# Recurrent stage of a hybrid decoder step: weight stream and scan in two passes instead of one interleaved loop per group

### What does this kernel compute?

```python
Acs = jnp.cumsum(dt * A.reshape(G, R), axis=2)
seg = Acs[:, :, :, None] - Acs[:, :, None, :]
decay = jnp.exp(jnp.where(tri[None, None, :, :, None, None], seg, -jnp.inf))
cb = jnp.einsum('bclgn,bcsgn->bclsg', Cm, Bm)
m = cb[..., None] * decay * dt[:, :, None]
y_diag = jnp.einsum('bclsgr,bcsgrp->bclgrp', m, x)
decay_end = jnp.exp(Acs[:, :, -1:] - Acs)
states = jnp.einsum('bclgn,bclgrp->bcgrpn', Bm, x * (decay_end * dt)[..., None])
# over chunks: s_in is the state carried in; s = s * exp(Acs[last]) + states
y_off = jnp.einsum('bclgn,bcgrpn->bclgrp', Cm, s_in) * jnp.exp(Acs)[..., None]
y = y_diag + y_off + d_skip * x
y = y * silu(z)
y = y * rsqrt(mean(y * y over a group's 512 channels) + eps) * norm_g
```

### What was edited?

`ssm` becomes two passes. `stream` projects all of z, x, B and C that is left in the order of the weights, 102 units of 8 products with 344 columns moving, four PSUM banks in turn; z is now made with features on partitions, and the sample rows' z is in the same units. SiLU(z) and the convolved x, B and C are stored to DRAM (`s_z`, `s_post`). The sample rows' steps run beside the stream. `scan` then takes 32 steps, chunk by chunk with the four groups of each, and loads each step's pieces from DRAM four steps ahead. The log of the decay is a product of float32r operands (cumulated sums, split in two parts, and a mask). The skip term, the diagonal part and the carried part are summed in one PSUM bank with features on partitions, so y is not turned afterwards; the square sums go through GpSimd and TensorE, and the root is exp(-0.5 ln). The input of the state (`xw`) is `xdt` times the end decay, one product on GpSimd; `xd` and the mask `seg` are no longer made there. The removed side is the code above; the added side, cut to its core:

```diff
+        blocks = [("z", 0, j) for j in range(4)]
+        for g in range(1, GROUPS):
+            blocks += [("x", g, f) for f in range(FBS)] + [("z", g, j) for j in range(4)]
+        NU = TC * len(blocks)
...
-                    pe.wait_ge(pre_done, u - 1)
-                w = slab_of(K, slab(g, f // 2))
+            def unit(u):
+                i, c = u // TC, u % TC
+                n = first + i // 2
+                if u % (2 * TC) == 0:
+                    pe.wait_ge(*ring_landed(K, n))
+                if u >= 4:
+                    kind, before = blocks[(u - 4) // TC][0], (u - 4) // TC
+                    pe.wait_ge(*((z_done if kind == "z" else pre_done), TC * nth(kind, before) + (u - 4) % TC + 1))
+                w = slab_of(K, n)
                 for k in range(KB):
-                    a = mm(ps[:, 6 + u % 2, 0:CW], w[:, k, P * (f % 2):P * (f % 2) + P],
-                           hT[:, k, CW * c:CW * c + CW], start=(k == 0), stop=(k == KB - 1))
+                    a = mm(ps[:, u % 4, 0:CW], w[:, k, P * (i % 2):P * (i % 2) + P], hT[:, k, CW * c:CW * c + CW],
+                           start=(k == 0), stop=(k == KB - 1))
                 a.then_inc(gemm, 1)
...
+            for c in range(TT):
+                a = mm(ps[0:HEADS, 4 + c // 4, P * (c % 4):P * (c % 4) + P], S.dta[:, c, :], K.le[:], start=True, stop=True)
+            a.then_inc(acs_ps, 1)
+            for u in range(NU + 4):
+                if u < NU:
+                    unit(u)
+                for g in range(GROUPS):
+                    if u == raw_at[g]:
+                        raw_rows(g)
+                    for q in range(2):
+                        if u == spread_at[g][q]:
+                            spread(g, q)
+                    if u == sum_at[g]:
+                        sum_sample_squares(g)
...
+            def silu(q):
+                act.wait_ge(conv_done, q + 1)
+                a.activation(post[:, q % NPOST, :], post[:, q % NPOST, :], ACT.Silu).then_inc(post_done, 1)
+                act.wait_ge(post_done, q + 1)
+                act.dma_start(A["s_post"][q], post[:, q % NPOST, :]).then_inc(post_out[q % NPOST], 16)
...
+                a.activation(zb[:, b % 2, CW * c:CW * c + w], ps[:, u % 4, 0:w], ACT.Silu).then_inc(z_done, 1)
+                if c == TC - 1:
+                    act.wait_ge(z_done, TC * (b + 1))
+                    act.dma_start(A["s_z"][b], zb[:, b % 2, :]).then_inc(z_out[b % 2], 16)
...
+            for n in range(N):
+                c, g = at(n)
+                cols = slice(P * c, P * c + P)
+                if n >= NIN:
+                    sp.wait_ge(skip_ps, n - NIN + 1)
+                sp.dma_start(post[:, n % NIN], A["s_post"].rearrange("f p n -> p f n")[:, FBS * g:FBS * g + FBS, cols])\
+                    .then_inc(post_in[n % NIN], 16)
+                if n >= NIN:
+                    sp.wait_ge(ygated, n - NIN + 1)
+                sp.dma_start(z[:, n % NIN], A["s_z"].rearrange("f p n -> p f n")[:, 4 * g:4 * g + 4, cols])\
+                    .then_inc(z_in[n % NIN], 16)
+                if n >= NIN + 2:
+                    store(n - NIN - 2)
...
+            def decay_state(n):
...
+                sh = by_head(state[:, g])
+                v.tensor_tensor(sh, sh, head_cols(S.c_dec, n), ALU.mult).then_inc(s_scaled, 1)
...
+            def weigh(n):
...
+                v.tensor_tensor(by_head(xw[:, n % 2]), by_head(xdt[:, n % 2]), head_cols(S.d_end, n), ALU.mult).then_inc(xw_done, 1)
...
+            def fold(n):
...
+                sq = ysq[:, n % 2]
+                v.tensor_tensor(sq[:, 0:2 * P], sq[:, 0:2 * P], sq[:, 2 * P:4 * P], ALU.add).then_inc(yfolded, 1)
...
+                pool.dma_start(S.segm[2 * GH:2 * GH + 2, n % NIN].rearrange("t (h l) -> t h l", l=P),
+                               A["s_acs"][:, GH * g:GH * g + GH, P * c:P * c + P]).then_inc(seg_in[n % NIN], 16)
...
+            weigh(0)
+            for n in range(N + 1):
+                if n + 1 < N:
+                    weigh(n + 1)
+                if GROUPS <= n < N:
+                    decay_state(n)
+                if n:
+                    fold(n - 1)
+                if n + NIN - 1 < N and n:
+                    load_sums(n + NIN - 1)
...
+            def front(n):
...
+                for j in range(4):
+                    t = tr(ps[:, XT, P * j:P * j + P], x[:, j], K.ident[:])
...
+                tr(ps[:, CB_B, BT], x[:, 4], K.ident[:])
+                mm(ps[:, CB_B, CB], x[:, 4], x[:, 5], start=True, stop=True).then_inc(cb_ps, 1)
...
+                for half in range(2):
+                    mm(ps[:, SEG + half, :], S.segw[:, g, c, :], S.segm[:, n % NIN, 4 * P * half:4 * P * half + 4 * P],
+                       start=True, stop=False)
+                    t = mm(ps[:, SEG + half, :], later[:], ident4[:].rearrange("p h l -> p (h l)"), start=False, stop=True)
...
+            def skip(n):
...
+                for j in range(4):
+                    t = mm(ps[:, Y_T + n % 2, P * j:P * j + P], skip_diag[:, 4 * g + j], post[:, n % NIN, j],
...
+            def carried(n):
...
+                mm(ps[:, OFF_Y, :], post[:, n % NIN, 5], state[:, g], start=True, stop=True).then_inc(yo_ps, 1)
...
+            def diagonal(n):
...
+                for r in range(GH):
+                    lanes = slice(HD * (r % 2), HD * (r % 2) + HD)
+                    t = mm(ps[lanes, Y_T + n % 2, P * (r // 2):P * (r // 2) + P], xdt[:, n % 2, HD * r:HD * r + HD],
+                           m[:, n % 2, r, :], start=False, stop=(c == 0 and r >= GH - 2))
...
+            def add_carried(n):
...
+                for j in range(4):
+                    t = mm(ps[:, Y_T + n % 2, P * j:P * j + P], yoff[:, n % 2, P * j:P * j + P], K.ident[:],
+                           start=False, stop=(j == 3))
...
+            def new_state(n):
...
+                mm(ps[:, SUM, :], cb_b[:, n % 2, BT], xw[:, n % 2, :], start=True, stop=True).then_inc(sp_ps, 1)
...
+            def sum_squares(n):
...
+                for j in range(2):
+                    t = mm(ps[:, CB_B, SQ], K.ones[:], ysq[:, n % 2, P * j:P * j + P], start=(j == 0), stop=(j == 1))
...
+            front(0)
+            for n in range(N + 1):
+                if GROUPS <= n < N:
+                    carried(n)
+                if n < N:
+                    skip(n)
+                if n + 1 < N:
+                    front(n + 1)
+                if n < N:
+                    diagonal(n)
+                    new_state(n)
+                if n:
+                    sum_squares(n - 1)
+                if GROUPS <= n < N:
+                    add_carried(n)
...
+                a.copy(cb_b[:, n % 2, :], ps[:, CB_B, 0:2 * P]).then_inc(cb_done, 1)
...
+                both = ps[:, SEG:SEG + 2, :].rearrange("p a n -> p (a n)")
+                a.activation(both, both, ACT.Exp).then_inc(m_exp, 1)
...
+                a.activation(ysq[:, n % 2], yT[:, n % NOUT].rearrange("p k n -> p (k n)"), ACT.Square)\
...
+                a.activation(logs[:, n % 2], ps[:, CB_B, SQ], ACT.Ln, bias=eps[:, 0:1], scale=1.0 / GW).then_inc(ylog, 1)
...
+                a.activation(spreads[:, n % 2], logs[:, n % 2], ACT.Exp, scale=-0.5).then_inc(yinv, 1)
...
+            for n in range(N + 1):
+                if n >= 2:
+                    root(n - 2)
+                if n:
+                    square(n - 1)
+                if n + 1 < N:
+                    keep_b(n + 1)
+                    decay(n + 1)
...
+                v.tensor_tensor(yT[:, n % NOUT], ps[:, Y_T + n % 2, :].rearrange("p (k n) -> p k n", k=4), z[:, n % NIN],
+                                ALU.mult).then_inc(ygated, 1)
...
+                v.tensor_tensor(by_head(yoff[:, n % 2]), by_head(ps[:, OFF_Y, :]), head_cols(S.e_acs, n), ALU.mult)\
...
+                v.tensor_tensor(by_head(xdt[:, n % 2]), by_head(ps[:, XT, :]), head_cols(S.dt, n), ALU.mult).then_inc(xdt_done, 1)
...
+                v.tensor_tensor(m[:, n % 2], ps[:, SEG:SEG + 2, :].rearrange("p a (h l) -> p (a h) l", l=P),
+                                cb_b[:, n % 2, CB].unsqueeze(1).to_broadcast([P, GH, P]), ALU.mult).then_inc(m_done, 1)
...
+                for j in range(4):
+                    k = 136 + 4 * g + j
+                    v.scalar_tensor_tensor(yT[:, n % NOUT, j], yT[:, n % NOUT, j], K.vecs[:, k:k + 1], s, ALU.mult, ALU.mult)\
+                        .then_inc(ynormed, 1)
...
+                    v.tensor_tensor(state[:, g], state[:, g], ps[:, SUM, :], ALU.add).then_inc(s_done, 1)
...
+            for n in range(N + 2):
+                if 1 <= n <= N:
+                    gate(n - 1)
+                if GROUPS <= n < N:
+                    scale_carried(n)
+                if n + 1 < N:
+                    prepare(n + 1)
+                if n >= 2:
+                    divide(n - 2)
+                if n < N:
+                    advance(n)
+                if n + 1 < N:
+                    mask(n + 1)
...
```

(221 more changed lines are left out.)

517 lines of the change are left out of this document (243 added, 274 removed).

### What did one profiled run look like?

How to read it: one execution, slowest core, us unless ns; L and a number is a source line. 1 busy time by engine, 2 the same in 40 slices (tenths; PEclk the granted TensorE clock), 3 DMA queues, 4 the chain that set the end, 5 groups by cost and what they waited for, 6 DMA issues and landing times. The chain is left out here.

```text
span 3216.7 us, 39531 instructions
## 1 busy us (share of the span) xinstructions
PE 2922.9 (91%) x15831; PEld 2373.2 (74%) x15831; DVE 1607.0 (50%) x2872; ACT 716.8 (22%) x1459; POOL 720.1 (22%) x439
## 2 busy tenths in 40 slices
PE   7999999989976879999999965999879999999997
PEld 5887566657864656775766844999869898898986
DVE  3323699435542446636456463254563444445455
ACT  3122211046741114324334252000030000000001
POOL 0000600032200122222132243232232232232320
PEclk9999999979985789999999987999989999999999
DMA  6110254300012220121210105322201111111111
GB/s 203 56 40 27 84 157 150 119 30 1 2 59 86 70 80 27 44 79 43 67 56 30 50 17 184 110 88 92 100 27 53 40 53 40 40 53 40 40 40 53
DMA packets 220322, 211.57 MB, mean 66 GB/s; under 512 B 15273, under 2 KB 201505, under 8 KB 219954
## 3 DMA queue, kind: packets, MB, share of 16 engines
q1 hardware_dynamic: 194412, 158.14, 16.1%
q10 hardware_dynamic: 20944, 34.86, 3.1%
q0 software_dynamic: 4784, 16.05, 1.3%
HBM read 165.32 MB, written 43.83 MB: 65 GB/s over the span
## 5 line engine op out<-in xcount | busy, mean ns | idle before, releaser
L2064 PE MATMUL ps<-h_lo,w_hi 128*128 128x344 f32 x1504 | 483.2, 321 | 38.6 <-DVE h_lo L2172 31.8
L2065 PE MATMUL ps<-h_hi,w_hi 128*128 128x344 f32 x1504 | 481.9, 320 | 0.0
L2066 PE MATMUL ps<-h_hi,w_lo 128*128 128x344 f32 x1504 | 481.8, 320 | 0.0
L2064 PEld LDWEIGHTS ps<-h_lo,w_hi 128*128 128x128 f32 x1504 | 284.5, 189 | 40.3 <-issue 35.5
L2046 POOL CAST w_hi<-w_raw 128x2048 fp32r<-128x2048 f32 (+1 forms) x50 | 97.2, 1944 | 836.0 <-PE ps L2066 801.3
L2065 PEld LDWEIGHTS ps<-h_hi,w_hi 128*128 128x128 f32 x1504 | 284.1, 189 | 0.2
L2066 PEld LDWEIGHTS ps<-h_hi,w_lo 128*128 128x128 f32 x1504 | 284.3, 189 | 0.0
L1526 PE MATMUL ps<-hT,ring 128*128 128x344 f32 x864 | 263.3, 460 | 0.0
L1605 PE MATMUL ps<-ring,hT 128*128 128x256 f32 x1024 | 237.8, 394 | 7.8 <-PEq L1176 6.8
L465 PE MATMUL ps<-ring,hT 128*128 128x256 f32 (+3 forms) x1152 | 238.0, 369 | 5.9 <-PEq L119 5.9
L2048 POOL TENSOR_TENSOR w_lo<-w_raw,w_hi 128x2048 fp32r<-128x2048 f32 (+1 forms) x50 | 233.7, 4675 | 4.0
(11 more groups left out here) (398 smaller groups left out, 5018.8 us busy)
## 6 DMA issues: line engine op xcount, KB each, us to landing
ring<-in_w_ada SPq DMA_DIRECT2D x24, 1024.0 KB, 7.5
ring<-in_w_in SPq DMA_DIRECT2D x23, 1024.0 KB, 5.2
w_raw<-in_w_ffn_in SPq DMA_DIRECT2D x44, 512.0 KB, 5.0
ring<-in_w_in SPq DMA_DIRECT2D x24, 512.0 KB, 8.3
w_raw<-in_w_ffn_out SPq DMA_DIRECT2D x10, 1024.0 KB, 5.0
s_sig<-sig ACTq DMA_DIRECT2D x16, 516.0 KB, 6.8
x<-s_sig ACTq DMA_DIRECT2D x16, 516.0 KB, 3.3
stt<-in_state_ssm SPq DMA_DIRECT2D x32, 256.0 KB, 3.6
```

Of the source, the lines that this page charges most:

```text
L2064: nc.tensor.matmul(out, ah, bl, start=(i == 0), stop=False)
L2065: nc.tensor.matmul(out, ah, bh, start=False, stop=False)
L2066: mm = nc.tensor.matmul(out, al, bh, start=False, stop=(i == len(terms) - 1))
```

### How long did it take before?

| what | value |
| --- | --- |
| median of 3 runs | 3225.16 us (3214.72 to 3228.82) |
| the profiled execution, time and span | 3218.5 us, 3216.7 us |
| busy over the span: TensorE, VectorE, ScalarE, GpSimd | 91%, 50%, 22%, 22% |
| first product of z in the recurrent stage, from the span's start | 1085.7 us |
| last product of the recurrent stage (the last final state's turn) begins | 1944.8 us |
| TensorE busy from 1300 to 1360 us, granted clock | 59.66 of 60 us, 1.00 |
| TensorE busy from 1120 to 1180 us, granted clock | 41.85 of 60 us, 0.76 |
| TensorE busy from 1900 to 1960 us, granted clock | 29.60 of 60 us, 0.82 |

### What was expected?

TensorE was taken to bound the recurrent stage; stream (490 and some 35 us), scan (275 us) and joint, fill and drain (35 us) sum to 835 against 859 us, so 3201 us, 8 times in 10 between 3152 and 3252 us.

### Did it help?

Faster: a run takes 3.1% less time than it did.

The kernel after takes 3125.22 us (median of 4, 3122.04 to 3127.68) against 3226.01 us for the kernel before, run beside it: ratio 0.9693, 95% interval 0.9668 to 0.9719, 101 us less. The two profiled executions differ by 91.5 us (spans of 3216.7 and 3125.2 us). In them the recurrent stage, from its first product to the end of the last final state's turn, went from 859.7 to 764.1 us (1088.3 to 1852.4 us), 95.6 us less; it began 2.6 us later, and what follows it took 1.5 us longer. So the gain lies in the stage. The stream runs from 1088.3 to 1591.1 us, the scan from 1596.4 us on.

A forecast was written before the change was run, and what follows sets the result against it.

The forecast's parts named there:

- what is removed: Old recurrent stage: sample rows' own z products, 32.3 us, and z with 256 columns, 223.7 us for 486 products, go.
- the sum for the new stage: Recurrent stage after the change: stream, scan, and joint, fill and drain together 835 us against 859, 24 us less.
- The scan's step: Each of the scan's 32 steps: 8.3 us of TensorE products, 8.6 us with some waits, 275 us for all.
- The diagonal part: In each scan step: small products at 0.24 us each, 2.0 us in all.
- the log decay: In each scan step: float32r products at a pitch of 0.16 us for 344 columns, 0.9 us in all.
- the 0.3 us put in for waits: In each scan step: some waits for the mask and the folded squares, raising 8.3 us to 8.6 us.
- The stream: First pass: 816 products at about 0.60 us, 490 us, plus the samples' spreads, turns and sums, some 35 us.
- the samples' spreads, turns and sums: Sample rows' work in the first pass, beside the projections: some 35 us.
- The joint, fill and drain: Joint of the two passes, fill of the scan and its drain, hidden behind nothing: 35 us.
- The strongest way to the other side: Scan held by a loop across engines or its loads and stores: 10.7 us a step, 67 us more, 3268 us.

### Why was the prediction wrong?

The main cause of the 101 us is that TensorE, which bounds the stage in both kernels, waits less there and runs more of the time at its full clock, and not that it does less work. Its waits fell from 79 to 14 us. Its busy time fell by 30 us (780.3 to 749.9 us), and by an estimate from the traces that is the clock: the mean granted clock of the stage rose from 0.93 to 0.98, while the work, counted at the price of each product at the full clock, is about the same (735 and 738 us). The sample rows' own z products with 8 columns stood for part of both: the kernel before with seven eighths of them cut was 36 us faster, and in its stage their own records took 28 us less and the other records 15 us less, while waits grew by 5 us. In the new kernel the work that this and the cheaper diagonal part free is taken up by new products in the scan. That TensorE's own work sets the new scan is shown one to one: 2.50 us more per step with the log decay in float32 made the kernel 80 us slower, 0.49 us more in the diagonal part made it 16 us slower. In the other direction the room is small: 0.60 us less per step, with the log decay's 18 rows filled up to 128, shortened the steady step by only 0.13 us, as TensorE then waited for GpSimd.

The prediction said faster, by 24 us (3201 us, 3152 to 3252). What bounds the stage and what is removed were right, and so was that VectorE and GpSimd need less time for a step than TensorE. What failed is the sum for the new stage, 835 us, which measured 764 us: most of its prices were taken from records of the old stage, which hold time at the lower clock, and each of its three parts came out too dear. By its terms:

- **The scan's step, 8.6 us, is the largest miss.** It measured 7.65 us; without the carried parts in the first four steps the 32 steps make 238 instead of 275 us. The diagonal part was priced with old products of 64 columns, 0.24 us each, so 2.0 us; it took 1.02 us. About half of that miss, 0.49 us, is shown to come from products on alternate halves of the output partitions, which overlap (without alternation it took 1.51 us); another 0.27 us is the clock in the price, as eight of the old products took 1.73 us at the full clock; the remaining 0.22 us stays unexplained. Against that the log decay was put at 0.9 us, from the pitch of float32r products in the merge stage, and took 1.72 us: there the weight loads were hidden behind the products, here none was (with the 18 rows of every other weight block filled up to 128 it took 1.12 us). Of the other groups the new state was 0.02 us dearer and the rest 0.06 to 0.24 us cheaper, and the 0.3 us put in for waits did not come: the steady step has none.
- **The stream, 525 us, took 503 us.** A product was priced 0.60 us, from a stage whose granted clock dipped below 1.00; at 1.00 nearly throughout, the level of 2.4 GHz, it took 0.58 us, 14 us less in all, and the samples' spreads, turns and sums with the cumulated sums took about 27 us instead of 35 us.
- **The joint, fill and drain, 35 us, took about 23 us:** 5.3 us of waiting for the first chunk, some 7 us in the first steps (245 us up to the last addition against 238 us), 11 us from there to the last final state.
- **The strongest way to the other side,** a step of 10.7 us held by a loop across engines, was not there: even with the scan in the order of groups, where each step needs the state of the step before, the kernel took 3124 us.

The carried product, a float32 product with 512 columns, has two records and took 0.86 us from its start to the next product's at the full clock. The Trainium skill, "FP8 and Floating Point Precision", section "TensorE Precision Notes", says that true FP32 takes four passes through the array. An estimate from that, four times 512 columns at 2.4 GHz, is 0.85 us; the trace agrees for this product.

GpSimd's one product for the state's input takes 1.07 us; none of TensorE's waits is for it, so it is off the path.

Left open: which part of the rewrite removed the 65 us of waits. No run undoes one part alone; only the order of the steps is ruled out as the reason. That the work before and after is equal is an estimate from the traces and was not tested by a run.

### What carries over to other kernels?

Price a new dense stage by products at the full clock, not by means from the stage that it replaces: those hold pipeline starts and time at the lower clock, and here they made the stream and most groups of the scan's step too dear. Count all waits of the bounding engine in the stage (79 us), not only the largest two (44 us): here a rewrite that gave it a steady row of work left 14 us. Split a gain in busy time into work and clock before naming its cause: here 30 us of busy time went while the work, by the estimate, stayed the same. And rows of tiny products can be worth folding into large ones even where the engine looks busy: cutting seven eighths of them took 36 us off the kernel before.

### What did the runs show of the hardware?

- Products with 64 weight columns and outputs on alternate halves of the partitions overlap: eight of them (16 records) took 1.02 us with the halves in turn, and 1.51 us with the four of one half first and then the four of the other. The Trainium skill, "TensorE: Matmul & The Clock Gate", Part 3, says that small products on different column groups of the array run concurrently; the trace agrees, though only in part of the time.
- A weight load was not hidden where weights of 18 and of 128 rows alternate: the float32r products with 512 columns started 0.43 us apart, against 0.23 to 0.33 us with 128 rows throughout.
- In the windows shown the mean granted clock was 0.76 to 0.94 at and just behind rows of 32 records with 8 columns, with TensorE shown busy all the time. In the kernel before it fell at or behind all eight such rows, in the kernel after with the same products added behind five of eight; with the rows cut to 4 records the same windows read 1.00.
